# Five stage openings: order of rows and weights, first taps and shifts on VectorE, constants waited for in parts

**Profiler page.** One profiled execution on the slowest core, in us unless ns is written; L12 is line 12 of the kernel. 1 busy time (PEld: TensorE's weight loads), 2 busy tenths in 40 slices (PEclk: granted clock), 3 DMA queues, 4 the chain that ended last, 5 costly groups with the idle time before them and its releaser, 6 DMA issues. The chain is left out here.

```text
span 8813.8 us, 83153 instructions
## 1 busy us (share of the span) xinstructions
PE 6911.6 (78%) x30058; PEld 4513.9 (51%) x30058; DVE 5228.3 (59%) x8462; ACT 1683.1 (19%) x3369; POOL 3526.7 (40%) x2894
## 2 busy tenths in 40 slices
PE   7989868788774777777779897687988747777776
PEld 5875658788342222222258666587873522222222
DVE  5533756653557677777565237565535477777774
ACT  1012234211111111111110222332111111111111
POOL 2310411200225777777634014021002257777775
PEclk8989989887887999999989898898878879999999
DMA  4334531121428999999933345311223299999998
GB/s 154 118 118 142 191 130 61 42 61 42 178 81 309 409 410 406 408 405 398 385 122 120 120 138 207 120 39 52 58 80 140 78 346 409 410 407 407 402 403 355
DMA packets 736190, 1952.34 MB, mean 222 GB/s; under 512 B 136137, under 2 KB 260874, under 8 KB 731788
## 3 DMA queue, kind: packets, MB, share of 16 engines
q0 software_dynamic: 368640, 1342.34, 38.4%
q1 hardware_dynamic: 367154, 604.87, 19.5%
HBM read 1807.28 MB, written 145.99 MB: 222 GB/s over the span
## 5 line engine op out<-in xcount | busy, mean ns | idle before, releaser
L722 PE MATMUL expert_acc<-expert_row,expert_diag 128*128 128x512 f32 x4992 | 2441.5, 620 | 887.5 <-DMA expert_row<-in_peer_v,expert_idx 570.2
L722 PEld LDWEIGHTS expert_acc<-expert_row,expert_diag 128*128 128x128 f32 x4992 | 880.7, 193 | 2425.5 <-issue 1349.0
L841 DVE CUSTOM_DVE_ANT_0 expert_junk<-expert_row,expert_h 128x1024 f32<-128x1024 f32 x1280 | 1554.2, 1221 | 904.9 <-DMA expert_row<-in_peer_u,expert_idx 848.8
L685 POOL DMA_INDIRECT expert_row<-in_peer_u,expert_idx x1280 | 1215.4, 950 | 571.0 <-issue 328.6
L685 POOL DMA_INDIRECT expert_row<-in_peer_v,expert_idx x1280 | 1221.3, 954 | 502.3 <-issue 285.3
L407 POOL TENSOR_TENSOR proj_wl<-proj_w,proj_wh 128x2048 fp32r<-128x2048 f32 (+1 forms) x80 | 444.7, 5559 | 995.3 <-DVE proj_wh L451 995.3
L754 ACT ACTIVATE expert_diag<-expert_ident,expert_wt 128x128 f32<-128x128 f32 x1248 | 464.9, 397 | 1637.2 <-PE expert_acc L722 1504.8
L382 PE MATMUL proj_ps<-proj_wl,proj_hT 128*128 128x512 f32 (+1 forms) x1600 | 634.1, 396 | 54.9 <-issue 49.0
L382 PE MATMUL proj_ps<-proj_wh,proj_hT 128*128 128x512 f32 (+1 forms) x1600 | 631.0, 394 | 0.0
L382 PE MATMUL proj_ps<-proj_wh,proj_hTl 128*128 128x512 f32 (+1 forms) x1600 | 630.1, 394 | 0.0
L2095 POOL TENSOR_TENSOR scan_kl<-scan_hkT,scan_ex 128x1024 f32<-128x1024 f32 x70 | 177.8, 2540 | 935.2 <-ACT scan_ex L2060 935.2
(11 more groups left out here) (466 smaller groups left out, 10673.4 us busy)
## 6 DMA issues: line engine op xcount, KB each, us to landing
proj_w<-in_w_in SPq DMA_DIRECT2D x30, 2048.0 KB, 9.8
na_modw<-in_w_mod_late SPq DMA_DIRECT2D x48, 1024.0 KB, 5.3
mcols_w<-in_w_in SPq DMA_DIRECT2D x32, 1024.0 KB, 6.5
scratch_PR<-proj_o SPq DMA_DIRECT2D x30, 1024.0 KB, 5.3
rprep_xs<-scratch_PR SPq DMA_DIRECT2D x30, 928.0 KB, 13.1
gprep_xs<-scratch_PR SPq DMA_DIRECT2D x30, 768.0 KB, 10.6
scratch_RQ<-rprep_res SPq DMA_DIRECT2D x10, 2304.0 KB, 7.2
rw_x<-scratch_RQ SPq DMA_DIRECT2D x40, 512.0 KB, 6.0
```

What stands on the lines that cost most here:

```text
L685: pool.indirect_dma_start(out=slot(kind, n), out_offset=None, in_=e.peer_u if kind == "dot" else e.peer_v, in_offset=bass.IndirectOffsetOn ...
L722: mm = pe.matmul(acc[:, i % 2, c, :], diag[:, done % DIAGS, :], slot("sum", n)[:, c * CHUNK:(c + 1) * CHUNK], start=(k == 0), stop=(k == P ...
L841: dve.tensor_tensor_reduce(junk[:, n % 2], slot("dot", n), flat(h[:]), 1.0, 0.0, ALU.mult, ALU.add, hid[:, k:k + 1]).then_inc(s.dot, 1)
```

**Starting point.**

| what | value |
|---|---|
| time, median of 3 | 8819.17 us |
| profiled execution | 8815.94 us, span 8813.8 us |
| TensorE (PE) busy | 6911.6 us, 78% of the span |
| VectorE (DVE) busy | 5228.3 us, 59% |
| ScalarE (ACT) busy | 1683.1 us, 19% |
| GpSimd (POOL) busy | 3526.7 us, 40% |
| DMA | 222 GB/s over the span |

**Computes.**

```python
def layer(x):                       # twice
    h = modulate(x, shift, scale)
    P = h @ w_in                    # columns for four mixers and the merge gates
    q, k, v = silu(centred_dwconv(P.gdn_qkv, conv))           # taps of 3 rows
    y_a = gated_delta_scan(l2(q), l2(k), v, gates)            # both directions
    y_b = neighbourhood_attention(P.na)
    y_c = hgrn_scan(P.hg)                                     # both directions
    xr = P.rw; prev, nxt = centred_shift(xr)
    xr = xr + mu[0] * (prev - xr) + mu[1] * (nxt - xr)
    y_d = rwkv_scan(lora_gates(xr))                           # both directions
    out = sum(sigmoid(P.merge[b]) * (y[b] @ w_branch[b]) for b in range(4)) @ w_out
    x = layer_norm(alpha * x + gate * out)
    return layer_norm(alpha * x + gate2 * peer(modulate2(x) @ peer_wq))   # product-key experts
```

**Modification.** In a projection VectorE splits the first row tile before the first weight block, TensorE turns two tiles ahead, and for the first pair of blocks VectorE makes the low parts too. In merge the gates and the attention rows of a tile are asked for before the norm's rows, and in every tile the attention branch is multiplied before the other branches are turned. In the gated-delta preparation VectorE takes the first tile's taps behind a semaphore for the taps' weights alone, and GpSimd starts after the first convolution. In the RWKV preparation all shifts run on VectorE and the second tile's rows are asked for after the constants. In the scans the first constants have a semaphore of their own, and masks and states are waited for where they are first used.

```diff
@@ -362,6 +362,7 @@
                         t.then_inc(s_t, 1)
 
                 turn(0)
+                turn(1)
 
                 def multiply(g, first, last):
                     for b in range(2):
@@ -370,8 +371,6 @@
                         pe.wait_ge(s_low, 4 * g + (2 * b + 2))
                         for m in range(TILES):
                             if first and not b:
-                                if m + 1 < TILES:
-                                    turn(m + 1)
                                 pe.wait_ge(s_h, 2 * (m + 1))
                             if not first or b:
                                 mine = len(ev[m % 2])
@@ -383,6 +382,8 @@
                                                    theirs[:, b, k, 0:width], start=(k == 0 and n_product == 0),
                                                    stop=(k == KD - 1 and n_product == 2))
                             mm.then_inc(s_mm, 1)
+                            if first and not b and m + 2 < TILES:
+                                turn(m + 2)
 
                 in_pairs(pe, multiply)
 
@@ -397,10 +398,11 @@
             @block.gpsimd
             def _(pool):
                 def split_low(g, first, last):
+                    if first:
+                        return
                     for b in range(2):
                         cols = slice(0, size(last, b))
-                        if not first:
-                            pool.wait_ge(s_mm, 2 * TILES * g + TILES * (b - 1))
+                        pool.wait_ge(s_mm, 2 * TILES * g + TILES * (b - 1))
                         for half in range(2):
                             blocks = slice(half * KD // 2, (half + 1) * KD // 2)
                             pool.wait_ge(s_high, 4 * g + (2 * b + half + 1))
@@ -425,8 +427,8 @@
                 dve.wait_ge(s_mc, 1)
                 four_blocks = lambda ap: ap.rearrange("p (q t) -> p q t", q=4)
 
-                def hidden():
-                    for i in range(2 * TILES):
+                def hidden(tiles):
+                    for i in range(2 * tiles[0], 2 * tiles[-1] + 2):
                         m, half = i // 2, i % 2
                         dve.wait_ge(s_mod, i + 1)
                         here = slice(4 * half, 4 * half + 4), slice(m * P, (m + 1) * P)
@@ -436,6 +438,8 @@
                         dve.wait_ge(s_h, i + 1)
 
                 def split_high(g, first, last):
+                    if first:
+                        hidden([0])
                     for b in range(2):
                         dve.wait_ge(s_w[b], 16 * g + 16)
                         if not first:
@@ -451,8 +455,12 @@
                             dve.scalar_tensor_tensor(out=w_high[:, b, blocks, cols], in0=w[:, b, blocks, cols],
                                                      scalar=4097.0, in1=dist[:, :, cols], op0=ALU.mult,
                                                      op1=ALU.subtract).then_inc(s_high, 1)
+                            if first:
+                                dve.wait_ge(s_high, 2 * b + half + 1)
+                                dve.tensor_tensor(w_low[:, b, blocks, cols], w[:, b, blocks, cols],
+                                                  w_high[:, b, blocks, cols], ALU.subtract).then_inc(s_low, 1)
                         if first and not b:
-                            hidden()
+                            hidden(range(1, TILES))
                         if b:
                             read_out(dve, dve.tensor_copy, 1, s_v, g, 0, size(last, 0), first)
                         elif not first:
...
                     if m >= 2:
                         sp.wait_ge(s_a, m - 1)
                     sp.dma_start(by_branch[:, m % 2, 1, :], e.Y[m * P:(m + 1) * P, :]).then_inc(s_y[m % 2], 16)
+
+                def load_gates(m):
                     if m >= 1:
                         sp.wait_ge(s_mix, m)
                     r = ROW_CTX if m == 0 else ROW_LAT + (m - 1) * P
                     sp.dma_start(gates[:], e.PR[r:r + P, COL['merge']:COL['merge'] + N_BRANCH * D]).then_inc(s_g, 16)
 
-                load_tile(0)
+                load_attention(0)
+                load_gates(0)
                 for b in ORDER:
                     sp.dma_start(wb[:, b * CB:(b + 1) * CB, :],
                                  e.w_branch[l, b].rearrange("(c p) d -> p c d", p=P)).then_inc(s_w[b], 16)
                 load_norm(1)
+                load_attention(1)
                 sp.dma_start(wo[:], e.w_out[l].rearrange("(k p) d -> p k d", p=P)).then_inc(s_wo, 16)
                 sp.dma_start(gamma[:], e.ln1_g[l].partition_broadcast(P)).then_inc(s_wo, 16)
                 sp.dma_start(beta[:], e.ln1_b[l].partition_broadcast(P)).then_inc(s_wo, 16)
                 for kind, m in turns:
                     if kind == "A":
                         if m:
+                            load_gates(m)
                             if m + 1 < TILES:
+                                load_attention(m + 1)
                                 load_norm(m + 1)
-                            load_tile(m)
                         continue
                     if m:
                         sp.wait_ge(s_new, m)
...
-                        while turned < (N_BRANCH if m or at else 1):
+                        while turned < (N_BRANCH if at else 1):
                             if turned == 1:
...
                 load(0)
+                sp.dma_start(cw[:].rearrange("p j w -> p (j w)"),
+                             e.gdn_conv[l].rearrange("j w -> (j w)").partition_broadcast(P)).then_inc(s.cw, 16)
                 ld = Loads(sp, s.weights)
-                ld(cw[:].rearrange("p j w -> p (j w)"),
-                   e.gdn_conv[l].rearrange("j w -> (j w)").partition_broadcast(P))
                 ab_cols = slice(COL['gdn_a'], COL['gdn_a'] + 16)
...
 
-                taps(0)
+                pool.wait_ge(s.conv, 1)
                 for m in range(TILES):
                     if m + 1 < TILES:
                         taps(m + 1)
+                    if m == 0:
+                        pool.wait_ge(s.weights, 80)
                     pool.wait_ge(s.rot, m + 1)
                     if m:
...
-                dve.wait_ge(s.weights, 96)
-
                 all_tiles = lambda ap: ap.unsqueeze(1).to_broadcast([P, TILES, 8])
+
+                def first_taps():
+                    xs = xs3[:, 0]
+                    dve.wait_ge(s.cw, 16)
+                    dve.wait_ge(s_load[0], 48)
+                    step(dve.tensor_tensor(xs[:, 1, :], xs[:, 1, :], cw[:, 1, :], ALU.mult))
+                    step(dve.tensor_tensor(xs[:, 2, :], xs[:, 2, :], cw[:, 2, :], ALU.mult))
+                    dve.tensor_tensor(xs[:, 1, :], xs[:, 1, :], xs[:, 2, :], ALU.add).then_inc(s.taps, 1)
+
+                first_taps()
+                dve.wait_ge(s.weights, 80)
                 step(dve.tensor_tensor(sm[:, 0], ab[:, :, 0:8], all_tiles(dtb[:]), ALU.add))
                 step(dve.tensor_scalar(sm[:, 1], sm[:, 0], 0.0, None, ALU.max))
...
                     if u >= 2:
                         sp.wait_ge(s.fin, 2 * (u - 1))
-                        sp.wait_ge(h.fin, u - 1)
                     for d, tile in enumerate(scan_tiles(u)):
                         sp.dma_start(gx[:, u % 2, d, :], e.GQ[tile * P:(tile + 1) * P, :]).then_inc(s_gx[u % 2], 16)
+
+                def load_hgrn(u):
+                    if u >= 2:
+                        sp.wait_ge(h.fin, u - 1)
                     for d, tile in enumerate(scan_tiles(u)):
                         r = first_row(tile)
                         for k, col in enumerate((COL['hg_q'], COL['hg_i'])):
@@ -1781,17 +1809,19 @@
 
                 load_z(0)
                 sp.dma_start(lb[:, 0, :], e.LB[l].partition_broadcast(P)).then_inc(s_lb, 16)
-                ld = Loads(sp, s_const)
-                ld(ident[:], e.ident)
-                load(0)
-                for dst, src in ((cum, e.cum), (ones, e.ones), (after, e.after), (below, e.below), (spans, e.spans),
-                                 (gstate[0], e.zero_state), (hstate[0], e.zero_state)):
-                    ld(dst[:], src)
-                ld(gstate[1][:], by_head(e.state_gdn[l]))
-                ld(hstate[1][:], by_head(e.state_hgrn[l]))
+                for dst, src in ((ident, e.ident), (cum, e.cum), (ones, e.ones)):
+                    sp.dma_start(dst[:], src).then_inc(s_first, 16)
+                load_gdn(0)
+                load_hgrn(0)
+                for dst, src in ((after, e.after), (spans, e.spans), (below, e.below)):
+                    sp.dma_start(dst[:], src).then_inc(s_const, 16)
+                for dst, src in ((gstate[0], e.zero_state), (hstate[0], e.zero_state),
+                                 (gstate[1], by_head(e.state_gdn[l])), (hstate[1], by_head(e.state_hgrn[l]))):
+                    sp.dma_start(dst[:], src).then_inc(s_begin, 16)
                 for u in range(TILES):
                     if u + 1 < TILES:
```

(64 more changed lines are left out.)

**Estimate beforehand.** Each opening was taken as bound by what its first instruction waits for. Projections' 48 us plus about 80 over both layers, less some lost in later waits, made 104 us off 8819.17: 8715 us, range 8665 to 8765.

**After the run.** Faster: a run takes 1.8% less time than it did.

The changed kernel takes 8671.47 us (median of 4 runs, 8660.15 to 8672.87), the kernel before 8824.24 us beside it (4 runs, 8818.88 to 8831.84): a ratio of 0.9817 (95% interval 0.9805 to 0.983). The quotient of the two medians, 0.9827, lies inside the interval and would give 8667 us, just inside the range. By the ratio about 161 us went where 104 were forecast; by the two traces it is 143.6.

A forecast was written before the change was run, and what follows sets the result against it.

The forecast's parts named there:

- the first scan: First scan's opening: TensorE's 42.8 us wait shrinks by 15 to 18 us a layer, the recurrence soon wanting the same data.
- the RWKV scan: RWKV scan's opening: of the 22.8 us wait about 5 come back, since its rows still come first.
- Projections: Four projection openings: first rows ahead of the weights and low parts on VectorE give 12 us each, 48 in all.
- Merge: Merge: attention rows cost 37.2 us in two waits; about 10 come back, the second being fetched early, the first not.
- RWKV preparation: RWKV preparation: two more passes per tile load VectorE by 21 us, but crowding with GpSimd ends; 4 us gained.
- Gated-delta preparation: Gated-delta preparation: about 4 us gained in a layer, because the later copies wait for TensorE.
- The discount: Last step of the sum: some of the gain is lost again in later waits, leaving 104 us less.
- The strongest way to the slower side: VectorE bounds both preparations and the projections' openings: 42 us of shifts, 37 of low parts, old waits; about 8898 us.

**Why the forecast had the way right and the size too small.**

The kernel takes 0.9817 of the time before (0.9805 to 0.983), 143.6 us less between the two traces, for three causes. VectorE no longer works beside GpSimd at the openings of the projections and of the RWKV preparation (42 and 25 us shorter); the scans no longer wait for states and masks before their first work (49); merge asks for its attention rows and gates sooner (26). The gated-delta preparation gained nothing that is the change's. By stages, and by runs that undid or made single parts:

- **Scans, 49 us between the two traces and 59 with the two scan stages changed alone.** Before, TensorE's first work waited 42.8 us in the first scan, for initial states used only later, and 22.8 us in the RWKV scan, for masks; now it waits 29.5 and 8.8 us, for its own rows. VectorE's first work in the first scan came 18.5 us sooner after the stage ahead. The forecast took 15 to 18 us a layer for the first scan, and 18 came back, but not for its reason: it let the rest of the wait stay because the recurrence soon wants the states, and in the changed kernel no wait for a state shows; the rest is the wait for the scan's own rows. For the RWKV scan it took 5 us a layer. There the rows land 14 us ahead of the last mask, and 6.5 us a layer were left at the stage's end between the two traces, 10.5 with the scan stages changed alone.
- **Projections, 42 us, forecast 48.** The forecast credited two things together: the first rows done ahead of the weights, and the weights' low parts moved to VectorE. With the low parts alone put back on GpSimd, the projections lost 36.7 of the 42.2 us again. A VectorE split of 2.29 us takes 6.47 beside GpSimd's subtraction, and the second block's low part ends one GpSimd pass late. The rows ahead of the weights and the earlier turns are worth the rest, 5.5.
- **Merge, 26 us, forecast 20.** The forecast named the right part: the second tile's attention rows are asked for early. TensorE's waits for attention rows in the first layer fell from 37.2 us to 15.9. Turning all branches before the first product again cost 6 us; putting the loads back in their old order cost 40, more than the whole gain, since the attention branch multiplied first behind late rows is slower than all branches behind them. The order of the turns alone, which I had thought before the runs to carry the gain, does not.
- **RWKV preparation, 25 us, forecast 8.** This is the term that was mis-sized most. The forecast set 21 us of added VectorE passes in a layer against about 25 that VectorE loses beside GpSimd, its crowding. The crowding cost more. In the first layer the first tile took 33.7 us beside GpSimd with four passes of the shift on VectorE, and 15.0 with all six and no GpSimd: 18.7 us. Three later operations of 0.69 us had taken 3.66, 4.47 and 2.81 beside GpSimd: 8.9 us. Waits gave 1.8. Against these stand 17.0 us for two more passes in each of four tiles, which leaves the 12.4 us of that layer. With the shift alone back on GpSimd the stage was 16.6 us longer over the two layers together; with the load order put back, the shift still on VectorE, it did not change (334.2 against 333.7 us). So the engine is the cause; the load order counts only while GpSimd works there, where it is worth the other 8.6 us.
- **Gated-delta preparation, nothing, forecast 8.** VectorE was ready 16 us sooner and waited 16 us longer: the first sigmoid stands in ScalarE's queue behind the read-outs of the merge-gate columns that TensorE multiplies there, and it came at the same time with the old code and the new. With the whole stage put back it took 304.7 us over both layers, with the change 304.6; the 5.2 us between the two traces show in the run with the scan stages changed alone too, which left this stage as it was (305.0). The forecast's reason, that later work waits for TensorE, was right, and its 4 us a layer were still too many.

**The step that failed** is the last one of the sum. Its terms came to 128 us, and 24 were taken off because "some of it" would be "lost again in later waits". Such a loss in waits did not show: attention and the experts, whose code did not change, came out 1.3 and 3.3 us longer over both layers, and the two scan stages changed alone were 59 us shorter at their ends, the whole kernel 72. What was lost again lies in the RWKV scan: VectorE's first work that depends on TensorE came 15 and 13 us sooner in the two layers and 12.9 us were left at the two ends, while TensorE's busy time in it rose from 799.7 to 816.8 us for the same instructions. In the last part of the first layer's, shown below, 6 us of this came with a mean granted clock of 0.75 instead of 0.79: TensorE worked longer there, it did not wait longer. The discount named no row, and it should have been a wider range, not a lower sum. The second fault is the RWKV preparation, 25 us and not 8. Without the discount and with that 25 the sum is 128 + 17 = 145 us, close to the traces' 143.6. That it comes so close is partly luck: the terms for the projections and the gated-delta preparation were too large by 6 and 3 us by the table, those for merge and the scans too small by 6 and about 5.

**The strongest way to the slower side**, VectorE bounding the preparations and openings with 79 us more work, failed on its premise: VectorE's busy time fell by 60 us, because what it took over costs less than what GpSimd's company had added to its own operations. With the low parts back on GpSimd, VectorE was busy 26.9 us longer in the projections; with the shift back there, 10.5 us longer in the RWKV preparation.

With the low parts back on GpSimd, GpSimd was busy from 61.87 to 68.47 us, and a VectorE split issued at 64.15 ended at 70.62, about its own 2.29 us after GpSimd's end. The Trainium skill, SBUF — State Buffer, section "Who interferes with whom", says that a VectorE instruction with two inputs in SBUF contends with a GpSimd instruction that reads SBUF. The split has two such inputs, and the trace agrees. Of VectorE's two-port modes the Trainium skill, SBUF — State Buffer, section "Who interferes with whom", says that whoever issues first gets the shared pair of ports for the whole instruction and the other blocks. The split here waited in that way too, for an instruction issued 2.28 us ahead of it.

What stays open is the spread between 49 and 59 us in the scans, of which 8 us lie in the RWKV scan. With the same code for the RWKV scan in six runs, its two executions together took 931 to 940 us. Busy times in the last part of its first execution, before and then in the changed kernel (window, its length, each engine's busy time and instructions, mean granted clock, DMA share, GB/s):

```profile
2030.00:2190.00 160.00, 145.29 (x1054) 141.98 (x1052) 52.49 (x76) 25.05 (x31) 4.66 (x2) 0.79 0.06 16
```

```profile
1975.00:2140.00 165.00, 151.53 (x1054) 148.21 (x1052) 52.63 (x76) 25.05 (x31) 4.66 (x2) 0.75 0.06 15
```

The same 1054 matmuls took 6 us longer at a mean clock of 0.75 instead of 0.79, both between the levels of 1.2 and 2.4 GHz. No run here shows what sets that share.

**What to carry to other kernels.**

Before pricing work that moves from GpSimd to VectorE, look for VectorE operations beside it that take longer than the same shape elsewhere: the move gives their excess back, and that can exceed the work taken over. At a stage's opening, compare the releaser of the first wait with what the first instruction reads; what it doesn't read can be waited for later, and most of the gain stays if nothing else ends last there. Do not discount a sum for losses that no row shows, and check an opening's next waiter too: one engine ready 16 us sooner was worth nothing where another engine's queue set the pace.

**What the runs showed of the hardware.**

With the next row's shift back on GpSimd in the RWKV preparation, GpSimd ran its subtraction from 1027.10 to 1031.65 us. Meanwhile VectorE's TENSOR_REDUCE took 0.69 us as elsewhere, but a TENSOR_SCALAR on 128x8 right behind it took 3.24 us and ended with the GpSimd operation; without GpSimd the same line takes 0.17 us. So of these two the smaller one waited, and size alone does not tell which VectorE operation is held up. GpSimd pays as well: its two-input subtraction over 1856 columns took 4.10 us in a later tile of that run and 6.01 where VectorE's pass had started just before it.

The Trainium skill, GPSIMD Engine Reference, section 3.1, gives 2293 ns for VectorE and 4497 ns for GpSimd for an fp32 add of 2048 columns. The subtraction of that size took 2.29 us on VectorE here, and 4.50 us on GpSimd at its quickest in the first projection of the run with the low parts back there, 6.74 at its slowest.
